# The pooling projection moved from each tile into the weights of the input projection

**Trace summary.** One profiled execution on the slowest core, in us unless ns is written; L12 is line 12 of the kernel. 1 busy time (PEld: TensorE's weight loads), 2 busy tenths in 40 slices (PEclk: granted clock), 3 DMA queues, 4 the chain that ended last, 5 costly groups with the idle time before them and its releaser, 6 DMA issues.

```text
span 949.2 us, 14119 instructions
## 1 busy us (share of the span) xinstructions
PE 925.3 (97%) x4388; PEld 771.2 (81%) x4388; DVE 789.1 (83%) x1203; ACT 522.3 (55%) x1012; POOL 270.5 (29%) x243
## 2 busy tenths in 40 slices
PE   5999999999999999999999999999999999999998
PEld 4887888878887778888888888888888888888886
DVE  7879999987789879797787968878797787978797
ACT  3236867676444747465464645546456463645543
POOL 0024444441100100605125070330705115070334
PEclk9999999999999999999999999999999999999999
DMA  9978454358255594754665455645655655555524
GB/s 353 402 241 284 160 175 137 112 180 276 77 155 177 185 346 139 272 210 179 221 212 187 177 209 196 258 154 190 232 205 192 221 196 202 177 196 202 220 88 178
DMA packets 96135, 193.97 MB, mean 204 GB/s; under 512 B 6512, under 2 KB 57440, under 8 KB 96096
## 3 DMA queue, kind: packets, MB, share of 16 engines
q1 hardware_dynamic: 90720, 182.02, 53.9%
q10 hardware_dynamic: 5376, 11.47, 3.5%
HBM read 176.30 MB, written 17.17 MB: 204 GB/s over the span
## 4 chain that ended last, share of the span: by engine, by line
PE 88%; DVE 4%; ACT 2%; DMA 2%; issue 1%; POOL 1%; ACTq 0%; SPq 0%; DVEq 0%; POOLq 0%
PE ps L2135 28%; PE ps L2137 27%; PE ps L2136 27%; DMA stage<-in_w_ada 1%; PE ps L2358 1%; PE ps L2233 1%; PE ps L2384 1%; DMA sq_m<-in_rel_bias_table 1%; PE ps L2173 1%; PE ps L2244 0%; DMA m_raw<-mixed_scratch 0%; PE ps L2223 0%; DVE acc L1366 0%; ACT s_sb L792 0%; DVE mod_col L1394 0%
## 5 line engine op out<-in xcount | busy, mean ns | idle before, releaser
L1301 POOL TENSOR_TENSOR x<-x,p1s 128x512 f32<-128x512 f32 x80 | 116.0, 1471 | 420.7 <-ACT p1s L998 420.1
L2135 PE MATMUL ps<-bs,ring 128*128 128x512 f32 x344 | 134.0, 390 | 0.8 <-DVE h_lo L1742 0.7
L2137 PE MATMUL ps<-bs,ring 128*128 128x512 f32 x344 | 133.9, 389 | 0.0
L2136 PE MATMUL ps<-bs,ring 128*128 128x512 f32 x344 | 133.9, 389 | 0.0
L1749 DVE TENSOR_TENSOR ring<-s,ring 128x512 fp32r<-128x512 f32 x88 | 69.7, 811 | 49.0 <-ACT ring L919 48.9
L2135 PE MATMUL ps<-h_hi,ring 128*128 128x512 f32 x272 | 106.1, 390 | 0.6 <-DVE h_lo L1742 0.6
L2136 PE MATMUL ps<-h_lo,ring 128*128 128x512 f32 x272 | 105.8, 389 | 0.0
L2137 PE MATMUL ps<-h_hi,ring 128*128 128x512 f32 x272 | 105.8, 389 | 0.0
L919 ACT ACTIVATE ring<-s 128x512 fp32r<-128x512 f32 x88 | 53.8, 623 | 66.5 <-PE ps L2137 66.5
L2135 PEld LDWEIGHTS ps<-bs,ring 128*128 128x128 f32 x344 | 64.6, 188 | 14.9 <-DVE h_lo L1742 1.1
L2136 PEld LDWEIGHTS ps<-bs,ring 128*128 128x128 f32 x344 | 64.6, 188 | 13.4
(11 more groups left out here) (293 smaller groups left out, 2333.7 us busy)
## 6 DMA issues: line engine op xcount, KB each, us to landing
bs<-bs_scratch SPq DMA_DIRECT2D x166, 512.0 KB, 6.1
stage<-in_w_ada SPq DMA_DIRECT2D x24, 512.0 KB, 6.2
raw_g<-in_w_gate SPq DMA_DIRECT2D x11, 1024.0 KB, 5.2
raw_u<-in_w_up SPq DMA_DIRECT2D x11, 1024.0 KB, 7.4
raw_d<-in_w_down SPq DMA_DIRECT2D x20, 512.0 KB, 4.2
ada_in_raw<-in_w_ada SPq DMA_DIRECT2D x16, 512.0 KB, 11.9
wi_raw<-in_w_in SPq DMA_DIRECT2D x8, 640.0 KB, 14.8
wo_raw<-in_w_out SPq DMA_DIRECT2D x8, 512.0 KB, 5.7
```

The source lines that it names most:

```text
L1301: pool.tensor_tensor(x1_half(t, 1), x1_half(t, 1), p1s[j][:, :], ALU.add).then_inc(pool_evac, 1)
L2135: pe.matmul(dst, s_hi, m_hi, start=start, stop=False, skip_group_check=onto)
L2136: pe.matmul(dst, s_hi, m_lo, start=False, stop=False, skip_group_check=onto)
L2137: return pe.matmul(dst, s_lo, m_hi, start=False, stop=stop, skip_group_check=onto)
```

**Old kernel.**

- median of three runs: 950.38 us (949.46 to 950.44)
- the profiled execution's own time: 951.0 us
- its span, first to last instruction: 949.2 us
- TensorE matmul busy: 925.3 us, 97% of the span
- VectorE busy: 789.1 us, 83%
- ScalarE busy: 522.3 us, 55%
- GpSimd busy: 270.5 us, 29%
- mean granted TensorE clock: 0.998

**Reference program.**

```
h = rmsnorm(x, norm1_gain) * (1.0 + scale1) + shift1
proj = h @ w_in                          # 1024 -> q 512 | k, v 256 | p 512
attn_out = sliding_window_attention(q, k, v, ...)
# pooling: four groups g of 128 channels, windows w = 2, 4, 8, 16
mixed[g] = (cs[t] - cs[t - w]) / min(t + 1, w) - p[g]       # running mean minus itself
pool_out[g] = (mixed[g] @ w_pool[g]) * pool_scale[g]        # 128 x 128 per group
merged = concat(rmsnorm(attn_out), rmsnorm(pool_out))
x = x + gate1 * (merged @ w_out)
x = x + gate2 * swiglu(h2)               # h2 from the second norm
```

**Patch.** It replaces the per-tile product with `w_pool` by a product with the weights, made once. In the opening, TensorE multiplies the p columns of each row block of `w_in` by `w_pool`, group by group (`fold_pool`, four 128x128 products for each of eight blocks, with plain float32 operands). For that the host hands over the p columns in a transposed layout (`in_wt_p`), which SyncE loads in four pieces of 512 KB behind `w_pool` and ahead of the q, k, v columns. High and low parts of the p columns are then made from the product in PSUM, and those of the q, k, v columns from the loaded rows, in the order of a list (`SPLITS`). In the loop, `pool_linear` is gone, ScalarE's `evac_y` scales the pooled sums with `pool_scale` while it copies them (four instructions per tile in place of one, from `mix_p` and not from PSUM), and stands at the end of the step before. The scaling of `w_pool` by GpSimd (L1285) and two loads on ScalarE's queue are gone, and the scaling of input tile 1 goes from VectorE to ScalarE.

```
 SPLITS = (("p", 0), ("p", 1), ("p", 2), ("p", 3), ("qkv", 0), ("p", 4), ("qkv", 1), ("p", 5), ("qkv", 2), ("p", 6),
           ("qkv", 3), ("p", 7), ("qkv", 4), ("qkv", 5), ("qkv", 6), ("qkv", 7))
...
 # SyncE
             load_xt(0)
+            sp.dma_start(wpl[:, :, :], w_pool[0].rearrange("g c d -> c g d")).then_inc(wt_in[0], 16)
+            for i in range(KT // 2):
+                sp.dma_start(wi_raw[:, 2 * i:2 * i + 2, PC], wt_p[i].rearrange("c j g k -> c j (g k)")
+                             ).then_inc((*wt_in, *wt_xres_in)[i], 16)
             for j in range(KT):
-                sp.dma_start(wi_raw[:, j, :], win_d[j * P:(j + 1) * P, :]).then_inc(piece_in[j], 16)
-            load_xt(1)
+                sp.dma_start(wi_raw[:, j, QKV], win_d[j * P:(j + 1) * P, QKV]).then_inc(piece_in[j], 16)
+                if j == KT // 2:
+                    load_xt(1)
...
 # ScalarE
-            act.dma_start(wpl[:, :, :], w_pool[0].rearrange("g c d -> c g d")).then_inc(const_in, 16)
-            act.dma_start(psc_bc, pool_scale[0].rearrange("(g d) -> g d", g=NP).partition_broadcast(P)
-                          ).then_inc(const_in, 16)
...
             def evac_y(t):
-                act.wait_ge(y_done, t + 1)
+                act.wait_ge(mixp_done, t + 1)
                 if t >= 1:
                     act.wait_ge(mixed_out, 16 * t)
                     act.wait_ge(sqm_done, t)
-                act.activation(mT[:, NPR:KT, :], bank4(7), ACT.Copy).then_inc(y_evac, 1)
+                for g in range(NP):
+                    last = act.activation(mT[:, NPR + g, :], mix_p[:, g, :], ACT.Copy, scale=vcol[:, PS + g:PS + g + 1])
+                last.then_inc(y_evac, 1)
...
                 if prepared(it + 1):
                     scale_rows(prepared(it + 1))
+                if 0 <= a < NT:
+                    evac_y(a)
                 if it + 2 < NT:
                     square_x(it + 2)
...
 # GpSimd
                     rms_x(1)
-                    pool.wait_ge(const_in, 16 * 5)
-                    pool.tensor_tensor(wpl[:, :, :], wpl[:, :, :], psc_bc, ALU.mult).then_inc(wpl_done, 1)
...
 # VectorE
+            def wi_low(part, j):
+                dve.wait_ge(wi_hi_done, split(part, j))
+                cols, src = (PC, bank(wp_bank(j))) if part == "p" else (QKV, wi_raw[:, j, QKV])
+                dve.tensor_tensor(wi_lo[:, j, cols], src, wi_hi[:, j, cols].bitcast(F32), ALU.subtract
+                                  ).then_inc(wi_lo_done, 1)
...
-            scale_x(1)
             h_low(1)
             fold_first(1)
...
 # TensorE
             transpose_sums(0, (0, 1))
-            keep_busy(10)
+            keep_busy(6)
+
+            def fold_pool(j):
+                wt_landed(pe, j // 2)
...
+                if j >= 5:
+                    pe.wait_ge(wi_lo_done, split("p", j - 5))
+                for g in range(NP):
+                    last = pe.matmul(bank4(wp_bank(j))[:, g, :], wi_raw[:, j, QW + KVW + g * P:QW + KVW + (g + 1) * P],
+                                     wpl[:, g, :], start=True, stop=True)
+                last.then_inc(wp_ps, 1)
...
-                if z in PROBS_FIRST:
-                    transpose_probs(z, 0)
-                    pool_linear(z)
-                    transpose_probs(z, 1)
-                elif 0 <= z:
-                    pool_linear(z)
+                if 0 <= z:
                     transpose_probs(z, 0)
                     transpose_probs(z, 1)
+                if z in P_FIRST:
+                    transpose_p(a)
```

More of the change, by code:

```diff
@@ L235, in build_program @@
         KG = QG + 1
[L236 removed]
+        PS = KG + 1
+        NV = PS + NP
         SCALE1, SHIFT1, GATE1, SHIFT2, SCALE2, GATE2 = 1, 0, 2, 3, 4, 5
@@ L248, in build_program @@
         assert sum(FOLDS) == len(BG) * KT
-        PROBS_FIRST = range(1, NT - 2)
+        P_FIRST = range(1, NT - 2)
         HALF0 = (0, 1, 3, 5)
@@ L334, in build_program @@
         bias_done = sem("bias_done")
-        wpl_done = sem("wpl_done")
+        wt_in = [sem(f"wt_in{i}") for i in range(2)]
+        wp_ps = sem("wp_ps")
         dve_chain = sem("dve_chain")
@@ L367, in build_program @@
         rsm_done = sem("rsm_done")
-        xres_in = [sem(f"xres_in{b}") for b in range(2)]
+        wt_xres_in = [sem(f"wt_xres_in{b}") for b in range(2)]
         mhi_done, mlo_done = sem("mhi_done"), sem("mlo_done")
@@ L725, in keep_shift, with wi_high @@
                 act.activation(dst, src, ACT.Copy).then_inc(shift_done, 1)
[L727 to L737, removed]
+            def wi_high(part, j):
+                if part == "p":
+                    act.wait_ge(wp_ps, j + 1)
+                    act.activation(wi_hi[:, j, PC], bank(wp_bank(j)), ACT.Copy).then_inc(wi_hi_done, 1)
+                else:
+                    act.wait_ge(piece_in[j], 16)
+                    act.activation(wi_hi[:, j, QKV], wi_raw[:, j, QKV], ACT.Copy).then_inc(wi_hi_done, 1)
+            for n, (part, j) in enumerate(SPLITS):
+                wi_high(part, j)
+                if n == 0:
+                    h_high_first(0, xs0_first, hhi0_first)
+                if n == 2:
+                    h_high_first(1, xs_done, hhi_done)
+                if (part, j) == ("qkv", 5):
+                    scale_rows(1)
             act.wait_ge(rel_done, 1)
@@ L1566, in _ @@
             scale_x_first(0, xs0_first)
-            wi_low(0)
-            h_low_first(0, hhi0_first, hlo0_first)
-            scale_x_first(1, xs_done)
-            wi_low(1)
-            h_low_first(1, hhi_done, hlo_done)
-            for j in range(2, KT):
-                wi_low(j)
-            scale_x(1)
+            for n, (part, j) in enumerate(SPLITS):
+                wi_low(part, j)
+                if n == 0:
+                    h_low_first(0, hhi0_first, hlo0_first)
+                if n == 2:
+                    scale_x_first(1, xs_done)
+                if n == 3:
+                    h_low_first(1, hhi_done, hlo_done)
             h_low(1)
@@ L2199, in project_first @@
                             last.then_inc(done, 1)
+                    if part == "p" and k < 4:
+                        fold_pool(k + 4)
             def project(t, dst, cols, done, rows=range(KT)):
@@ L2218, in project_shift, with transpose_p @@
                     last.then_inc(shift_ps, 1)
+            def transpose_p(a):
+                pe.wait_ge(p_evac, a + 1)
+                if a >= 1:
+                    pe.wait_ge(pT_evac, a)
+                for g in range(NP):
+                    last = pe.transpose(bank4(7)[:, g, :], p_sb[:, g * P:(g + 1) * P], ident[:, :])
+                last.then_inc(pT_done, 1)
             def transpose_probs(t, ch):
@@ L2236, in attend @@
                 last.then_inc(pv_done, 1)
-            def pool_linear(t):
-                pe.wait_ge(mixp_done, t + 1)
-                pe.wait_ge(pT_evac, t + 1)
-                pe.wait_ge(wpl_done, 1)
-                for g in range(NP):
-                    last = pe.matmul(bank4(7)[:, g, :], wpl[:, g, :], mix_p[:, g, :], start=True, stop=True)
-                last.then_inc(y_done, 1)
             def sum_squares(t):
@@ L2313, in _ @@
                     last.then_inc(qT_done, 1)
-                    pe.wait_ge(p_evac, a + 1)
-                    if a >= 1:
-                        pe.wait_ge(y_evac, a)
-                    for g in range(NP):
-                        last = pe.transpose(bank4(7)[:, g, :], p_sb[:, g * P:(g + 1) * P], ident[:, :])
-                    last.then_inc(pT_done, 1)
+                    if z not in P_FIRST:
+                        transpose_p(a)
                 if it == NT + 1:
```

61 lines of the change are left out of this document (37 added, 24 removed).

**After the run.** Change in run time: +0.37%.

The changed kernel takes 953.65 us (median of seven executions, 952.37 to 955.36), the kernel before beside it 950.44. The ratio is 1.0037, with a 95% interval of 1.0025 to 1.005: slower by 3.2 us where 2.5 were forecast, and inside the forecast's own range. The profiled execution is the longest of the seven, 955.36 us with a span of 953.6, so its rows show more than the median: 4.4 us against the span before. By the first transposes of the next block (245.60 us, before 242.15) the changed kernel is 3.45 us behind. From there to the end of the span the program is the same, and its length differs from execution to execution: 708.0 us here, 707.05 before, 706.6 in a second profile of the changed kernel.

What follows compares the result with a forecast made beforehand. TensorE bounds the opening, then a chain through ScalarE, then TensorE and VectorE equally full. 1.9 + 0.4 + 0.4 - 1.9 + 1.7 = +2.5 us gives 952.9 us, range 951.9 to 955.

Steps and rivals of the forecast that it cites:

- The opening: Start to first scores: weight products delay tile 1 by 2.9 us, to 40.1, and VectorE's first scores by 1.9 us.
- The 1.7 us put down to the clock: First projection before the change: 15.6 us passed where 13.9 were reckoned, the missing 1.7 being a lower granted clock.
- the +1.9: First scores: TensorE carries 2.9 us there, VectorE had been 1.0 us late, so its start moves by 1.9 us.
- the price of the load of `w_pool`: Opening: 0.6 us by rate or 1.9 by packets, so the weight products begin between 18.0 and 19.3.
- The splitting costs nothing on top: Opening: low parts of tile 1 ready about 1 us before TensorE needs them; without that cover the excess adds to 2.9.
- evac_y: Steps 1 and 2: ScalarE's 1.2 us copy in a worse spot delays VectorE by 0.4 us in each step.
- The loop: Tile steps to about 192 us: TensorE's save gives -1.9 us, collisions with GpSimd's adds cost +1.7.
- TensorE's save: Loop: TensorE saves 0.89 us per step, worth only VectorE's three waits, 0.20, 0.81 and 0.89: -1.9 us.
- collisions: Steps 4 to 7: earlier GpSimd adds hold back VectorE, half of 0.8 us each: +1.7 us, between nothing and 3.2.
- TensorE's waits, expected in steps 4 to 7: Sign in the profile after: TensorE waits for the probabilities or p, while VectorE's waits of 0.20 and 0.81 are gone.
- the prediction's reading of it: Loop: by the skill's blocking rule every earlier add costs its full length, taking collisions to their upper bound, 3.2 us.
- the clock dips again: Rival, opening: the clock dips again or loads come later than assumed, +1.7 us on the forecast, 954.6; chance 0.15.

Runs made afterwards that it cites:

- e11: Kernel before, with 12 idle products of ones between project_first and tile 1's first projection, the opening's delay alone: 953.11 us, 1.0017.
- e8: Kernel before, with three of the four pool_linear products per tile left out, so only TensorE saves work: 950.73 us, 1.0004.
- e9: Changed kernel, with two of TensorE's waits (heads of steps 3 and 8) filled with work that changes nothing: 952.84 us, 1.0011 to the kernel before.
- e7: Changed kernel without the 32 weight products, with ten more idle products ahead of the first projection: 955.22 us, 1.0055 to the kernel before.
- e2: Changed kernel, with GpSimd's window adds held back until VectorE is past its folds: 952.96 us, 1.0024 to the kernel before.
- e3: Kernel before, with GpSimd's window adds held back until VectorE is past its folds: 950.87 us, 0.9997.
- e12: The changed kernel itself, unedited, run as a yardstick on the same chip: 954.60 us, 1.0032 to the kernel before.
- e10: Changed kernel, with window adds held back, two TensorE waits filled, and square_x(4) with its DMA issues moved behind step 3's copies: 952.98 us, 1.0019 to the kernel before.
- e1: Changed kernel, with ScalarE's evac_y moved to the next step, ahead of evac_o: 954.62 us, 1.0037 to the kernel before.

**Why the prediction was right, and what it missed.**

**The opening** was right in size. Tile 1 was forecast at 40.1 and starts at 39.75; VectorE's first scores were forecast near 77.9 and stand at 77.66 (+1.71 for +1.9), with the clock full from 20 to 30 us. e11 prices the delay by itself at 1.6 us. Two errors cancel in the forecast length of the first projection. The 1.7 us put down to the clock were 1.0: at a full clock the first projection takes 14.57 us and not 13.9, since its first three row blocks take 1.9 to 2.0 us each (e8) and not 1.74. And the four groups behind it add 3.0 us and not 3.56, so that the measured 17.59 us fit the forecast's 17.5 (13.9 and 3.56). Besides, the +1.9 are counted from an execution with a fall in the opening. Of the executions of the kernel before most have a mean clock of 1.000 (17 of 30 in the batch of e9), and in e8, without that fall, VectorE takes the first scores at 75.26 in place of 75.95 us. The weight products began at 18.67 us, between the bounds of 18.0 and 19.3, but TensorE was at its idle products until then, so the price of the load of `w_pool` isn't settled. "The splitting costs nothing on top" held here; e7 shows the condition that the prediction put to it, with the cover gone and 1.38 and 0.50 us of waits in its place.

**evac_y** was forecast at 0.4 for each of two steps. VectorE lost 0.28 us between the first and second scores and 1.69 between the second and third. This is the term that was mis-sized, for two reasons. p comes late too, by 0.68 us, which the forecast had counted as covered by the wait. And the clock falls behind the two waits. In e9, without the fall, the two steps cost 1.3 us together (1.88 us behind at the first scores, 3.19 at the third), against 0.8 forecast.

**The loop** was right in its mechanism: the forecast had -1.9 for TensorE's save and +1.7 for collisions (half of 0.8 in each of four steps is 1.6), -0.2 in all, and -0.16 was measured. That the two meet so closely is luck, since the fall of the clock in step 8 is in the measured number; in e9, without it, the stretch is 0.94 us shorter than before. The waits of 0.20 and 0.81 us are gone, VectorE's busy time grew by 1.33 us, and e2 and e3 show that the adds cause it. TensorE's waits, expected in steps 4 to 7, came late: 0.22 us in step 6, 0.97 in step 7, 2.01 at the head of step 8. The adds did come earlier: from VectorE's third scores to the first add of step 4 it is 16.7 us in both kernels, but in steps 5, 6 and 7 it is 1.36, 1.34 and 0.88 us less in the changed one (150.14, 170.75 and 193.01 us; before 147.82, 168.41 and 190.21). That the save is worth only what VectorE waits is shown by e8, and from the other side by e2: with VectorE freed, 2.0 us of the save appear by the seventh scores. The Trainium skill (SBUF — State Buffer, Who interferes with whom) calls the contention for the shared port pair an exclusive lock; by the prediction's reading of it each earlier add costs its full length, an estimate of 3.2 us. The rows have 1.33, so not every earlier add met one more instruction.

**What was missing** is the price of a waiting TensorE. The rival "the clock dips again" had a price near that of both falls together, 1.7 us, but was looked for in the opening only. It came behind the wait of step 3, and where TensorE had been made faster: it now reaches step 8 two microseconds ahead of VectorE and stands still, and the clock falls. e9 against e12 puts the falls at 1.8 us. The sum can be made at one clock, with the executions of e9 to e12 and of the kernel before beside them whose mean clock is 1.000: 951.27 us before, 952.54 with the delay alone, 952.97 for the changed kernel with its waits filled. So about 1.3 us are the opening and 0.4 `evac_y` with the loop; the split is rough, since e11 delays tile 1 by 2.6 us and the changed opening by 3.0 against a full clock, and executions at a mean of 1.000 spread by 1.2 to 2.9 us. The falls then bring the changed kernel to 954.62, its median at 0.996. The kernel before has a mean clock below 1.000 in 13 of 30 executions; with them its median is 951.70. That leaves 2.9 us between the medians of this batch, within the interval of the first measurement.

Left open: whether a fall always follows the wait of step 3 (it did in three of the profiles with 1.5 to 1.9 us there, and did not in five others with the same wait); why the wait of 1.97 us in the opening is followed by a fall in the profile before and by none in those of e8 and e11; and why half of e10's executions lose the clock.

**What to carry to other kernels.**

Where two engines are full side by side, work taken from one of them comes back as its waits, so price it by the other engine's waits. Then look at how long the faster one will stand still: if it is TensorE, a wait can cost the clock of the products behind it, and a few idle products in the wait are cheaper. A shared-memory collision shrinks when the side engine's work starts beside instructions that lose less by it (e2: 2.0 us net of the new losses), but that pays only if no third limit stands right behind.

**What the hardware showed.**

In all five profiles with a wait of 2.0 us for VectorE at the head of step 8 the clock fell in 205 to 210 us (0.66 to 0.86); in those where it was 1.4 us or less it stayed at 1.00. e1's wait of 2.01 us for ScalarE had one behind it too, 0.66 in 195 to 200 us. The Trainium skill (TensorE: Matmul & The Clock Gate, HAM oscillation — how this bites in real kernels) describes such falls as the result of waits between groups of products; the traces of step 8 agree, and e9 turns the falls off by filling the waits. In the opening and in step 3 like waits had a fall behind them in some profiles only. Two falls weigh nearly the 0.2% that a measurement can tell, 1.8 us by e9 and e12. The medians by mean clock go the same way: in the batch of e9 the kernel before takes 951.27 us at a mean clock of 1.000 and 952.63 at 0.998, and the changed kernel 952.93 at 0.998 (one execution) and 954.62 at 0.996. At one and the same mean clock executions of this batch still differ by up to 2.9 us. The mean clock of each execution should be read beside its time before a difference of this size is explained by anything else.
